# Another order of the steps in the four attention stages of a fused six-stage transformer kernel

**Profile.** The page is one execution under the profiler, slowest core; times in us unless marked ns, Lnnn a source line. Parts: engine busy times, 40 slices in busy tenths (PEclk is TensorE's granted clock), DMA queues, the critical chain, the costliest instruction groups (busy, mean ns, idle before and its releaser), DMA issues.

```text
span 920.5 us, 14619 instructions
## 1 busy us (share of the span) xinstructions
PE 890.2 (97%) x5650; PEld 766.0 (83%) x5650; DVE 650.6 (71%) x1182; ACT 490.2 (53%) x890; POOL 42.7 (5%) x73
## 2 busy tenths in 40 slices
PE   8999999799999899999999999999999999999997
PEld 8998988688977788777888888878997788888885
DVE  4769686765776657777786786785656778678676
ACT  5464474655775467553554545445655365454541
POOL 2005000100001100001000000000000100000000
PEclk9999999999999899999999999999999999999999
DMA  8945534374455562112566555645352456665551
GB/s 309 308 163 151 184 115 149 123 254 138 140 159 182 194 204 93 61 59 101 194 206 206 191 180 183 202 159 207 124 166 80 151 190 207 205 196 178 182 199 46
DMA packets 45504, 155.06 MB, mean 168 GB/s; under 512 B 5404, under 2 KB 8060, under 8 KB 45436
## 3 DMA queue, kind: packets, MB, share of 16 engines
q1 hardware_dynamic: 40688, 141.78, 46.2%
q10 hardware_dynamic: 4748, 12.36, 4.3%
HBM read 152.78 MB, written 1.34 MB: 167 GB/s over the span
## 4 chain that ended last, share of the span: by engine, by line
PE 88%; DVE 7%; ACT 3%; issue 1%; POOL 1%; DMA 0%; DVEq 0%; ACTq 0%
PE ps L2012 16%; PE ps L2027 13%; PE ps L765 8%; PE ps L2011 7%; PE ps L658 6%; PE ps L659 6%; PE ps L660 6%; PE ps L675 4%; PE ps L677 4%; PE ps L676 4%; PE ps L845 3%; PE ps L897 2%; PE ps L854 2%; DVE wlo L626 2%; PE ps L777 2%
## 5 line engine op out<-in xcount | busy, mean ns | idle before, releaser
L626 DVE TENSOR_TENSOR wlo<-raw,whi 128x1024 fp32r<-128x1024 f32 (+1 forms) x263 | 314.2, 1218 | 41.6 <-ACT whi L620 41.0
L620 ACT ACTIVATE whi<-raw 128x1024 fp32r<-128x1024 f32 (+1 forms) x263 | 271.7, 1047 | 97.6 <-DMA raw<-in_ws 34.1
L2012 PE MATMUL ps<-t,whi 128*128 128x512 f32 x640 | 221.7, 396 | 0.0
L2011 PE MATMUL ps<-t,wlo 128*128 128x256 f32 x560 | 156.2, 279 | 0.0
L658 PE MATMUL ps<-t,whi 128*128 128x256 f32 (+1 forms) x480 | 139.3, 290 | 0.3 <-ACT arena L1642 0.3
L659 PE MATMUL ps<-t,whi 128*128 128x256 f32 (+1 forms) x480 | 136.0, 283 | 0.0
L660 PE MATMUL ps<-t,wlo 128*128 128x256 f32 (+1 forms) x480 | 135.9, 283 | 0.0
L2012 PEld LDWEIGHTS ps<-t,whi 128*128 128x128 f32 x640 | 115.9, 188 | 22.5
L2011 PEld LDWEIGHTS ps<-t,wlo 128*128 128x128 f32 x560 | 105.6, 189 | 3.5
L2027 PE MATMUL ps<-whi,r 128*128 128x512 f32 x352 | 98.0, 389 | 0.0
L658 PEld LDWEIGHTS ps<-t,whi 128*128 128x128 f32 (+1 forms) x480 | 91.8, 191 | 5.7 <-issue 3.9
(11 more groups left out here) (268 smaller groups left out, 1272.6 us busy)
## 6 DMA issues: line engine op xcount, KB each, us to landing
raw<-in_ws SPq DMA_DIRECT2D x256, 512.0 KB, 4.2
vecs<-in_vecs ACTq DMA_DIRECT2D x12, 512.0 KB, 6.6
arena<-in_ws ACTq DMA_DIRECT2D x5, 512.0 KB, 4.6
raw<-in_ws SPq DMA_DIRECT2D x4, 384.0 KB, 3.3
tb<-brow ACTq DMA_DIRECT2D x8, 192.0 KB, 5.1
rows<-in_mem SPq DMA_DIRECT2D x2, 512.0 KB, 3.9
x<-in_x SPq DMA_DIRECT2D x1, 1024.0 KB, 10.3
rows<-in_ws ACTq DMA_DIRECT2D x2, 512.0 KB, 3.3
```

The costliest lines, as they stand in the source:

```text
L620: a.i.activation(whi[:, j % NSPLIT, 0:n], raw[:, j % NRAW, 0:n], ACT.Copy).then_inc(*a.sig("hi", u))
L626: d.i.tensor_tensor(wlo[:, j % NSPLIT, 0:n], raw[:, j % NRAW, 0:n], whi[:, j % NSPLIT, 0:n].bitcast(F), ALU.subtract).then_inc(*d.sig("lo" ...
L2011: p.i.matmul(ps[:, b, 0:T], wl[:, k, :], thi[:, k, :], start=False, stop=False)
L2012: mm = p.i.matmul(ps[:, b, :], wh[:, k, :], t2[:, k, :], start=k == 0, stop=k == 7)
```

**Starting point.**

| | before |
|---|---|
| time, median of 3 runs | 922.33 us (922.07 to 922.71) |
| profiled execution, its own time | 922.33 us |
| its span | 920.5 us |
| TensorE matmul busy | 890.2 us (97%) |
| TensorE weight load busy | 766.0 us (83%) |
| VectorE busy | 650.6 us (71%) |
| ScalarE busy | 490.2 us (53%) |
| mean granted TensorE clock | 0.994 |

**Computes.**

```
# even layer: indexed sparse attention (DSA) and retention
h = rms_norm(x); z = h @ w_in_even
o_a = dsa_attention(q, k, v, q_idx, k_idx, w_idx) * silu(gate_a)   # 64 keys of each row by a top-k
o_b = head_group_norm(retention(rotary(q), rotary(k), v)) * silu(gate_b)
x = x + rms_norm(concat(o_a, o_b) @ w_out_even)
# odd layer: differential attention and latent attention (MLA)
x = x + rms_norm(concat(diff, mla) @ w_out_odd)
# layer 3 (NSA) and layer 4 (MOBA), each with a memory attention and a convolutional feed-forward part
x = layer_norm(ALPHA * x + concat(o_main, o_mem) @ w_out)
x = layer_norm(ALPHA * x + conv_ffn(x))
```

**Patch.** The change gives the steps of the lists EVEN, ODD, NSA and MOBA another order. No step is added, dropped or altered, and the feed-forward parts stay. The last steps of EVEN and of NSA and the first steps of ODD and MOBA stay in place. The parts of the diff that are spoken of below, from EVEN (mask and scores; mixing), ODD (latent input `l2`, differential heads, end of the stage), NSA and MOBA:

```diff
...
-        ("tile", "e_k", 0), ("ret", 3), ("tile", "e_k", 1), ("ret", 4), ("tile", "e_k", 2), ("tile", "e_k", 3), ("ret", 5),
-        ("top_mask",), ("log", d0), ("ret", 6), ("tile", "e_ag", 0), ("tile", "e_ag", 1), ("mul", d0), ("tile", "e_ag", 2),
...
-        ("gate", "b", 0), ("proj", "e", 0, 0), ("proj", "e", 0, 1), ("proj", "e", 1, 0), ("gate", "b", 1), ("mix", "e", 2),
-        ("fin", d2), ("proj", "e", 1, 1), ("lo", d2), ("proj", "e", 2, 0), ("mix", "e", 3), ("proj", "e", 3, 0), ("proj", "e", 4, 0),
-        ("proj", "e", 5, 0), ("proj", "e", 6, 0), ("proj", "e", 2, 1), ("proj", "e", 3, 1), ("proj", "e", 7, 0), ("norm", "e", 0),
...
+        ("top", 7), ("tile", "e_q", 1), ("ret", 0), ("tile", "e_q", 2), ("ret", 1), ("top_mask",), ("tile", "e_q", 3), ("ret", 2),
+        ("tile", "e_k", 0), ("ret", 3), ("tile", "e_k", 1), ("ret", 4), ("tile", "e_k", 2), ("ret", 5), ("tile", "e_k", 3),
+        ("log", d0), ("ret", 6), ("tile", "e_ag", 0), ("tile", "e_ag", 1), ("mul", d0), ("tile", "e_ag", 2), ("log", d1),
...
+        ("proj", "e", 0, 0), ("proj", "e", 0, 1), ("proj", "e", 1, 0), ("gate", "b", 1), ("fin", d2), ("mix", "e", 2), ("lo", d2),
+        ("proj", "e", 2, 0), ("proj", "e", 1, 1), ("proj", "e", 3, 0), ("proj", "e", 2, 1), ("mix", "e", 3), ("proj", "e", 4, 0),
+        ("proj", "e", 5, 0), ("proj", "e", 6, 0), ("proj", "e", 3, 1), ("proj", "e", 7, 0), ("norm", "e", 0), ("proj", "e", 4, 1),
...
-        ("fin", l1), ("tile", "o_k", 2), ("val", l2), ("tile", "o_k", 3), ("chunk", "o_cg", 0, 0), ("fin", l2), ("log", x0),
...
-        ("chunk", "o_cg", 3, 1), ("mul", x1), ("mul", x2), ("turn", x1, 0), ("val", x0), ("fin", x0), ("val", x1), ("turn", x2, 0),
-        ("fin", x1), ("val", x2), ("fin", x2), ("proj", "o", 0, 0), ("gate", "c", 0), ("gate", "c", 1), ("proj", "o", 0, 1),
-        ("proj", "o", 1, 0), ("proj", "o", 2, 0), ("mix", "o", 2), ("proj", "o", 1, 1), ("proj", "o", 3, 0), ("mix", "o", 3),
-        ("w1load", 0), ("w1load", 1), ("proj", "o", 2, 1), ("proj", "o", 4, 0), ("proj", "o", 5, 0), ("w1load", 2),
-        ("proj", "o", 3, 1), ("proj", "o", 6, 0), ("proj", "o", 7, 0), ("proj", "o", 4, 1), ("proj", "o", 5, 1), ("norm", "o", 0),
-        ("proj", "o", 6, 1), ("T", 5, 0), ("proj", "o", 7, 1), ("norm", "o", 1), ("w1load", 3),
...
+        ("val", l2), ("chunk", "o_cg", 0, 0), ("fin", l2), ("lo", l1), ("tile", "o_k", 3), ("log", x0), ("chunk", "o_cg", 0, 1),
...
+        ("turn", x1, 0), ("val", x0), ("fin", x0), ("turn", x2, 0), ("val", x1), ("proj", "o", 0, 0), ("fin", x1), ("val", x2),
+        ("fin", x2), ("gate", "c", 0), ("gate", "c", 1), ("proj", "o", 1, 0), ("proj", "o", 0, 1), ("proj", "o", 2, 0),
+        ("proj", "o", 1, 1), ("mix", "o", 2), ("proj", "o", 3, 0), ("proj", "o", 2, 1), ("mix", "o", 3), ("w1load", 0), ("w1load", 1),
+        ("w1load", 2), ("w1load", 3), ("proj", "o", 4, 0), ("proj", "o", 5, 0), ("proj", "o", 6, 0), ("proj", "o", 7, 0),
+        ("proj", "o", 3, 1), ("proj", "o", 4, 1), ("norm", "o", 0), ("proj", "o", 5, 1), ("proj", "o", 6, 1), ("T", 5, 0),
+        ("proj", "o", 7, 1), ("norm", "o", 1),
...
-        ("tile", "b_k", 5), ("tile", "b_q", 5), ("log", g5), ("add_x", "b", 0), ("proj", "b", 0, 0), ("log", g6), ("turn", g4, 1),
...
+        ("chunk", "b_v1", 1, 0), ("fin", g3), ("chunk", "b_v1", 1, 1), ("tile", "b_k", 4), ("tile", "b_q", 4), ("tile", "b_k", 5),
+        ("turn", g4, 0), ("turn", g4, 1), ("tile", "b_q", 5), ("log", g5), ("add_x", "b", 0), ("proj", "b", 0, 0), ("val", g4),
...
```

More of the change, by code:

```diff
@@ L474, in _build @@
         ("chunk", "e_av", 0, 0), ("chunk", "e_av", 1, 0), ("chunk", "e_av", 2, 0), ("T", 1, 1), ("chunk", "e_av", 3, 0), ("rt", 0, 1),
-        ("chunk", "e_av", 0, 1), ("rt", 0, 2), ("tile", "e_idx", 0), ("chunk", "e_av", 1, 1), ("chunk", "e_av", 2, 1),
+        ("chunk", "e_av", 0, 1), ("rt", 0, 2), ("chunk", "e_av", 1, 1), ("tile", "e_idx", 0), ("chunk", "e_av", 2, 1),
         ("chunk", "e_av", 3, 1), ("tile", "e_idx", 1), ("tile", "e_idx", 2), ("tile", "e_rot", 0), ("rt", 1, 0), ("iw",), ("rt", 1, 1),
-        ("score", 0), ("tile", "e_rot", 1), ("rt", 1, 2), ("score", 1), ("top", 0), ("rt", 2, 0), ("tile", "e_rot", 2),
@@ L478, in _build @@
[L478 to L481, removed]
@@ L482, in _build @@
-        ("tile", "e_k", 0), ("ret", 3), ("tile", "e_k", 1), ("ret", 4), ("tile", "e_k", 2), ("tile", "e_k", 3), ("ret", 5),
-        ("top_mask",), ("log", d0), ("ret", 6), ("tile", "e_ag", 0), ("tile", "e_ag", 1), ("mul", d0), ("tile", "e_ag", 2),
-        ("log", d1), ("turn", d0, 0), ("turn", d0, 1), ("log", d2), ("mul", d1), ("tile", "e_ag", 3), ("val", d0), ("turn", d1, 0),
-        ("mul", d2), ("chunk", "e_bg", 0, 0), ("chunk", "e_bg", 0, 1), ("turn", d1, 1), ("silu", "e"), ("chunk", "e_bg", 1, 0),
@@ L486, in _build @@
-        ("fin", d0), ("turn", d2, 0), ("chunk", "e_bg", 1, 1), ("val", d1), ("fin", d1), ("turn", d2, 1), ("chunk", "e_bg", 2, 0),
-        ("lo", d0), ("chunk", "e_bg", 2, 1), ("chunk", "e_bg", 3, 0), ("chunk", "e_bg", 3, 1), ("val", d2), ("lo", d1),
-        ("gate", "b", 0), ("proj", "e", 0, 0), ("proj", "e", 0, 1), ("proj", "e", 1, 0), ("gate", "b", 1), ("mix", "e", 2),
-        ("fin", d2), ("proj", "e", 1, 1), ("lo", d2), ("proj", "e", 2, 0), ("mix", "e", 3), ("proj", "e", 3, 0), ("proj", "e", 4, 0),
@@ L490, in _build @@
-        ("proj", "e", 5, 0), ("proj", "e", 6, 0), ("proj", "e", 2, 1), ("proj", "e", 3, 1), ("proj", "e", 7, 0), ("norm", "e", 0),
-        ("proj", "e", 4, 1), ("proj", "e", 5, 1), ("proj", "e", 6, 1), ("proj", "e", 7, 1), ("T", 3, 0), ("norm", "e", 1),
+        ("score", 0), ("tile", "e_rot", 1), ("score", 1), ("rt", 1, 2), ("top", 0), ("top", 1), ("tile", "e_rot", 2), ("rt", 2, 0),
+        ("chunk", "e_bv", 0, 0), ("tile", "e_rot", 3), ("chunk", "e_bv", 0, 1), ("top", 2), ("brow",), ("chunk", "e_bv", 1, 0),
@@ new lines, in _build @@
+        ("chunk", "e_bv", 1, 1), ("rope", 0), ("top", 3), ("chunk", "e_bv", 2, 0), ("rope", 1), ("chunk", "e_bv", 2, 1), ("top", 4),
+        ("chunk", "e_bv", 3, 0), ("rope", 2), ("rope", 3), ("top", 5), ("tile", "e_q", 0), ("top", 6), ("chunk", "e_bv", 3, 1),
+        ("top", 7), ("tile", "e_q", 1), ("ret", 0), ("tile", "e_q", 2), ("ret", 1), ("top_mask",), ("tile", "e_q", 3), ("ret", 2),
+        ("tile", "e_k", 0), ("ret", 3), ("tile", "e_k", 1), ("ret", 4), ("tile", "e_k", 2), ("ret", 5), ("tile", "e_k", 3),
@@ new lines, in _build @@
+        ("log", d0), ("ret", 6), ("tile", "e_ag", 0), ("tile", "e_ag", 1), ("mul", d0), ("tile", "e_ag", 2), ("log", d1),
+        ("turn", d0, 0), ("turn", d0, 1), ("log", d2), ("mul", d1), ("tile", "e_ag", 3), ("val", d0), ("turn", d1, 0), ("mul", d2),
+        ("turn", d1, 1), ("chunk", "e_bg", 0, 0), ("silu", "e"), ("chunk", "e_bg", 0, 1), ("fin", d0), ("turn", d2, 0), ("lo", d0),
+        ("chunk", "e_bg", 1, 0), ("chunk", "e_bg", 1, 1), ("val", d1), ("fin", d1), ("turn", d2, 1), ("chunk", "e_bg", 2, 0),
@@ L492, in _build @@
+        ("chunk", "e_bg", 2, 1), ("chunk", "e_bg", 3, 0), ("chunk", "e_bg", 3, 1), ("lo", d1), ("val", d2), ("gate", "b", 0),
+        ("proj", "e", 0, 0), ("proj", "e", 0, 1), ("proj", "e", 1, 0), ("gate", "b", 1), ("fin", d2), ("mix", "e", 2), ("lo", d2),
[3 rows of a table added]
     ]
@@ L503, in _build @@
         ("chunk", "o_lora", 0, 1), ("lam",), ("chunk", "o_lora", 1, 1), ("chunk", "o_lora", 2, 1), ("chunk", "o_lora", 3, 1),
[L504 to L507, removed]
@@ L508, in _build @@
-        ("turn", l0, 0), ("turn", l0, 1), ("tile", "o_dg", 3), ("tile", "o_k", 0), ("turn", l1, 0), ("turn", l1, 1), ("mul", l2),
-        ("silu", "o"), ("val", l0), ("tile", "o_k", 1), ("turn", l2, 0), ("fin", l0), ("val", l1), ("lo", l0), ("turn", l2, 1),
-        ("fin", l1), ("tile", "o_k", 2), ("val", l2), ("tile", "o_k", 3), ("chunk", "o_cg", 0, 0), ("fin", l2), ("log", x0),
-        ("lo", l1), ("chunk", "o_cg", 0, 1), ("chunk", "o_cg", 1, 0), ("chunk", "o_cg", 1, 1), ("log", x1), ("lo", l2),
@@ L512, in _build @@
-        ("chunk", "o_cg", 2, 0), ("log", x2), ("chunk", "o_cg", 2, 1), ("mul", x0), ("chunk", "o_cg", 3, 0), ("turn", x0, 0),
-        ("chunk", "o_cg", 3, 1), ("mul", x1), ("mul", x2), ("turn", x1, 0), ("val", x0), ("fin", x0), ("val", x1), ("turn", x2, 0),
-        ("fin", x1), ("val", x2), ("fin", x2), ("proj", "o", 0, 0), ("gate", "c", 0), ("gate", "c", 1), ("proj", "o", 0, 1),
[4 rows of a table removed]
+        ("chunk", "o_v", 0, 0), ("chunk", "o_v", 0, 1), ("chunk", "o_v", 1, 0), ("chunk", "o_v", 1, 1), ("chunk", "o_v", 2, 0),
@@ new lines, in _build @@
+        ("chunk", "o_v", 2, 1), ("chunk", "o_v", 3, 0), ("tile", "o_q", 0), ("chunk", "o_v", 3, 1), ("tile", "o_q", 1), ("l2",),
+        ("tile", "o_q", 2), ("tile", "o_q", 3), ("uq", 0), ("tile", "o_kr", 0), ("uq", 1), ("ukv",), ("tile", "o_dg", 0), ("log", l0),
+        ("tile", "o_dg", 1), ("log", l1), ("mul", l0), ("tile", "o_dg", 2), ("log", l2), ("turn", l0, 0), ("mul", l1), ("turn", l0, 1),
```

(41 more changed lines are left out.)

**Predicted.** The prediction took TensorE to bound the kernel, busy 97% of the span. It summed 922.3 - 4.6 us of waits removed + 2.5 us of new waits to about 920.2 us, and predicted 920.0 us, between 913.5 and 926.

**Outcome.** The kernel now needs 0.64% more time.

The changed kernel takes 930.08 us (928.11 to 931.45, 6 runs) where the kernel before, timed beside it and earlier, takes 923.65 us (922.07 to 926.03, 6 runs): a ratio of 1.0064, with a 95% interval of 1.005 to 1.008. It is slower by 6.4 us. Of the six executions of the kernel before, the three earlier ones took 922.07 to 922.71 us and the three timed beside the changed kernel 924.59 to 926.03 us; against these alone the loss is 5.2 us (930.08 - 924.84). The profiled execution took 931.36 us, its span is 929.6 us and its mean granted clock 0.988.

What follows compares the result with a forecast made beforehand.

Steps and rivals of the forecast that it cites:

- TensorE's instructions are the same, so only idle time and clock can move.: Whole kernel: TensorE is busy 97% and that busy time stays; only its idle time and lower-clock stretch can change.
- 1.4 us out, as the mask is made three tiles earlier.: Even stage: the scores' 1.4 us wait for the mask's reduction goes, as the mask is made three tiles earlier.
- 1 us out in the differential heads, through a projection in front of the last value product.: Differential heads: of 2.0 us at the turn behind softmax scaling and 0.7 us on copied probabilities, 1 us goes.
- 1.2 us out at the start of NSA, as one more projection covers the norm.: Before the transposes that start the NSA stage: the 1.2 us wait goes, one more projection covering the norm.
- About 1 us out in NSA and MOBA.: NSA and MOBA stages: about 1 us of waits goes; no single places were given.
- New waits of 2.5 us.: Attention stages: new waits add 1 us at differential scores, 0.5 us at a mix transpose, 1 us at other adjacencies.
- The scores that follow directly on their tile of keys: First differential group: its scores lose their filler and wait for ScalarE, which may be splitting weights first; +1 us.
- the mix transpose: Even stage: the second mix transpose has one projection less before its user; +0.5 us.
- other adjacencies: Other steps that newly stand next to each other, places not given; +1 us.
- The clock left as it is.: Seam between the odd and NSA stages, 305 to 320 us: granted clock 0.77 costs about 3.4 us, taken as unchanged.
- The base of 922.3 us: The time taken for the kernel before, from which savings were subtracted and to which new waits were added.
- The other side named: ScalarE or VectorE blocks on a step moved ahead, starving TensorE of weights; second clock drop 3.4 us: 926 us; slower 0.23.

**Why the prediction was wrong.**

The prediction was 920.0 us, 2.3 us less than the 922.3 us that it took for the kernel before. The changed kernel takes 930.08 us: 6.4 us more than the kernel before at first, and 3.7 us more when the two were timed again together. The main cause of the loss is four waits that the new order makes. With TensorE kept busy by dummy products at the idle spots, so that its clock stayed full in both orders, the new order took 924.25 us and the old one 920.49 us; with the three places that make the four waits put back (the first retention step, the last tile of keys of ODD, two steps of NSA) and the rest of the new order left, it took 920.21 us.

- *TensorE's instructions are the same, so only idle time and clock can move.* Right. The busy time that rose by 5.9 us in the profile is the same work at a lower clock: 10.4 us of clock lost in four stretches after, 3.4 us before.
- *1.4 us out, as the mask is made three tiles earlier.* Wrong. The wait is still 1.4 us after, although the mask is made even five tiles earlier by the lists. The masking and reduction of the scores that release it stand in VectorE's queue behind the retention's norm, weight splits and the softmax scaling of the group before, in both traces; the top-k mask was not the last thing that ended there.
- *1 us out in the differential heads, through a projection in front of the last value product.* Wrong. The wait on the copied probabilities (0.7 us) went, but the turn's wait grew from 2.0 us in two pieces to 2.4 us in one, and to 3.5 us in three in an execution with only ODD reordered, where the clock stayed full behind the first. With the clock full, these heads wait some 0.8 us longer than before.
- *1.2 us out at the start of NSA, as one more projection covers the norm.* Wrong. The wait is 1.2 us in both traces. It is that of the second half of the rows, whose norm can start only after the last projection; more projections ahead of the first half's transposes cannot cover it.
- *About 1 us out in NSA and MOBA.* Wrong. In NSA 0.7 us of wait came at the second turn of a group, because the projection that stood between the two turns moved away and both use one bank, and 0.6 us at the value product that now follows its compressed probabilities at once. With only NSA in the new order the kernel was 1.0014 times the kernel before (0.9996 to 1.0031). In MOBA the scores wait 1.0 us in two pieces before and after.
- *New waits of 2.5 us.* The mechanism was right and the size too small. The scores that follow directly on their tile of keys wait 0.6 us (1 us was given), the mix transpose waits nothing (0.5 us was given), and "other adjacencies" was given 1 us where the retention product alone waits 1.1 us and NSA another 1.3 us. The four waits sum to 3.0 us by the profile, and taking them away gained 4.0 us; the 1 us between the two figures is not explained by a row. The one missed altogether is the retention: a last top-k step of 1.6 us moved in front of the decay in VectorE's queue, while its user on TensorE came one tile nearer.
- *The clock left as it is.* Wrong for the profiled pair, and it makes 5.9 us of the 9.1 us between those two spans. But most of that is not the order's doing: filling the idle spots gained 5.4 us in the old order and 5.8 us in the new one. How much clock the new order costs above the old one stays open. The loss was 6.4 us against all executions of the kernel before, 5.2 us against the three timed beside it and 3.7 us when timed again, and 3.8 us of it is there with the clock full; so it is between nothing and some 2.6 us.
- *The base of 922.3 us* was low: it is the median of three executions, and later medians of the same kernel were 925.85 us (25 runs) and 926.51 us (7 runs).
- *The other side named*, VectorE blocked by a step moved ahead plus a further clock drop, at 926 us, was close in kind: VectorE's queue was the worst of the four, though it starved TensorE of a decayed score and not of weights, and three more stretches lost clock and not one.

So the sum failed in both signs: 4.6 us to be saved became about 0.3 us in the profile (0.7 us gone, 0.4 us added at the turn) and a small loss with the clock full, and 2.5 us of new waits became 3.0 to 4.0 us.

**What to carry to other kernels.**

When only the order changes, list for each wait that is to go the last thing that ended before it, in its engine's own queue; a wait falls only if that one moves. Then look at every step that lost the filler in front of it, and at every pair of steps that share a bank: each such adjacency cost 0.6 to 1.1 us here. Every engine that walks the list gets the new order, not only the one it was made for. Before two orders that differ by half a per cent are ranked, fill the idle spots of the limiting engine in both: that took the clock out of the comparison, and gained more (5.4 us) than lay between the orders (3.8 us with the clock full).

**What the runs showed of the hardware.**

TensorE's granted clock fell to its lower level, 1.2 of 2.4 GHz, though TensorE never waited more than 2.4 us at a time in the stages where that happened. In the profile after, a single wait of 2.4 us in the differential heads ends at 279.5 us; the clock was 1.00 until 279 us and 0.50 from 280 to 282 us. Over the seam of EVEN and ODD it stood at 0.91, where the waits were 0.5, 1.6, 2.1 and 1.1 us. The same steps with the same four waits had 1.00 in the kernel before and 0.91 with only NSA reordered, so the length of the idle spots alone does not decide it; what else does, no run here shows. One and the same program, the kernel before, had a mean granted clock of 0.988 to 0.994 in 25 executions, which took 922.38 to 928.61 us.

The page "TensorE: Matmul & The Clock Gate" of the Trainium skill, section "A second HAM failure mode: psum-queue depth-cycling", tells of short idle times between groups of matmuls that make the clock swing between its two levels. This case's traces agree: the profile after has four such stretches, and the same four stretches stand at 1.00 in the new order with its idle spots filled. The filling was 48 dummy products with the identity, two matmuls each (5746 against 5650). In the kernel with the three places put back as well, the same dummies left one of the four stretches at 0.91.
